# Gates of a product-key expert layer spread over pairs of blocks, from pair 38 on, 8 and 4 tokens a pair

### Which function is being tuned?

```python
def peer_2(xn, w_q, sub_keys, u_tab, v_tab):
    q = (t @ w_q).reshape(n_tok, PEER_HEADS, 2, PEER_HALF)          # 8 heads
    sc = jnp.einsum("thpk,hpnk->thpn", q, sub_keys)                 # 128 keys a list
    s_top, i_top = lax.top_k(sc, PEER_TOPK)                         # 16
    cand = s_top[:, :, 0, :, None] + s_top[:, :, 1, None, :]
    cand_idx = i_top[:, :, 0, :, None] * PEER_NKEYS + i_top[:, :, 1, None, :]
    best, pos = lax.top_k(cand.reshape(n_tok, PEER_HEADS, kk), PEER_TOPK)
    idx = jnp.take_along_axis(cand_idx.reshape(n_tok, PEER_HEADS, kk), pos, axis=-1)
    g = jax.nn.softmax(best, axis=-1)
    ...
        act = jax.nn.gelu(jnp.einsum("phkd,pd->phk", u_tab[idx], tb))
        out = jnp.einsum("phk,phkd->pd", g * act, v_tab[idx])
```

### What does the change do?

The gates begin at pair 38 instead of 35. A pair has three groups of four tokens, two ahead of its first block and one ahead of its second (before: two groups ahead of each block, four a pair), and so takes the 64 groups over 22 pairs instead of 16. ScalarE takes the exponentials ahead of pair 30 instead of 31. After the one-hots of a block VectorE makes the low part of the block after it, not of the block itself. `LOW_EVERY`, the assumed VectorE time after which a low part is put in, is 1.45 instead of 1.5.

```diff
-        TOP = 35
+        TOP = 38
+        GPP = 3
+
+        def gate_turns(p):
+
+            left = T // 4 - GPP * (p - TOP)
+            return (min(2, max(0, left)), min(1, max(0, left - 2)))
...
-                def down_pair(p, at=None, gate_turn=None):
+                def down_pair(p, at=None, turns=(0, 0)):
                     if p >= 2:
 
                         pe.wait_ge(S(f"act_done{l}"), more_pairs(at) + (p - 1))
                     for k in range(2):
-                        if gate_turn is not None:
-                            gates(gate_turn + k)
+                        for i in range(turns[k]):
+                            gates(GPP * (p - TOP) + k * turns[0] + i, 2 * GPP * 3 * at[0] if at else 0)
                         down_block(down_block_no(l, p), p, k, at)
...
+                def gates(g, extra=0):
+                    half = g % 2
+                    pe.wait_ge(S(f"onehot{l}"), extra + (g + 1))
+                    if g >= 2:
+                        pe.wait_ge(S(f"g_evac{l}"), extra + (g - 1))
+                    for k in range(4):
+                        last = mm(PS[half][:, k * P:(k + 1) * P], onehot[0][half][:, k * P:(k + 1) * P],
+                                  onehot[1][half][:, k * P:(k + 1) * P], start=True, stop=True)
+                    last.then_inc(S(f"g_ps{l}"), 1)
...
                 for p in range(TOP, TOP + 4):
-                    down_pair(p, None, 2 * (p - TOP))
+                    down_pair(p, None, (2, 1))
                 with pe.Fori(0, 2) as q:
                     for p in range(TOP + 4, TOP + 10):
-                        down_pair(p, (q, 12), 12 * q + 2 * (p - TOP))
+                        down_pair(p, (q, 12), (2, 1))
                 for p in range(TOP + 16, PAIRS):
-                    down_pair(p)
+                    down_pair(p, None, gate_turns(p))
...
-                with act.Fori(0, 4) as q:
+                with act.Fori(0, 3) as q:
                     for p in range(6, 12):
                         down_pair(p, (q, 12))
-                for p in range(30, TOP - 4):
+                for p in range(24, TOP - 8):
                     down_pair(p)
                 for tt in range(TT):
                     act.wait_ge(S(f"gate_sub{l}"), tt + 1)
                     A_(tv[:, tt, :, :], tv[:, tt, :, :], ACT.Exp).then_inc(S(f"gate_exp{l}"), 1)
-                for p in range(TOP - 4, TOP):
+                for p in range(TOP - 8, TOP):
                     down_pair(p)
...
-            LOW_EVERY = 1.5
+            LOW_EVERY = 1.45
...
-                lows_to(max(lows, 2 * (TOP - 4)))
+                lows_to(max(lows, 2 * (TOP - 8) + RING))
                 for tt in range(TT):
                     dve.wait_ge(S(f"gate_exp{l}"), tt + 1)
...
-                for it in range(T // 8):
-                    gates(it)
-                    lows_to(2 * TOP + it + 1)
+                g = 0
+                for p in range(TOP, PAIRS):
+                    for k in range(2):
+                        for _ in range(gate_turns(p)[k]):
+                            gates(g)
+                            g += 1
+                        lows_to(max(lows, min(2 * PAIRS, 2 * p + k + 2)))
                 lows_to(2 * PAIRS)
```

More of the change, by code:

```diff
@@ L997, in down_pair, with gates @@
                     act.dma_start(dst, wf[:, p % 2, :]).then_inc(S(f"z_out{l}_{p % 2}"), 16)
[L999 to L1005, removed]
+                def gates(g, extra=0):
+                    act.wait_ge(S(f"g_ps{l}"), extra + (g + 1))
+                    t0 = extra * 4 + g * 4
+                    dst = G[:, :, t0:t0 + 4] if isinstance(extra, int) else G[:, :, ds(t0, 4)]
+                    A_(dst, PS[g % 2][:, :].rearrange("p (t i) -> p i t", t=4), ACT.Copy)\
+                        .then_inc(S(f"g_evac{l}"), 1)
                 for p in range(6):
                     down_pair(p)
-                with act.Fori(0, 4) as q:
+                with act.Fori(0, 3) as q:
                     for p in range(6, 12):
                         down_pair(p, (q, 12))
-                for p in range(30, TOP - 4):
+                for p in range(24, TOP - 8):
                     down_pair(p)
@@ L1436, in peer @@
                              tv[:, tt, :, 0:1].to_broadcast([P, PH, TOPK]), ALU.subtract))
-                    assert lows <= 2 * (TOP - 4) + RING
+                    assert lows <= 2 * (TOP - 8) + RING
                     link(v.tensor_copy(tv[:, tt, :, :], pick[:, tt, 2, :].rearrange("p (h k) -> p h k", h=PH)),
@@ L1475, in peer, with gates @@
                                        PS[2 + tt][:, 0:3 * P].rearrange("p (a t) -> p a t", a=3)), f"pickT_ready{l}")
[L1478 to L1489, removed]
-                dve.wait_ge(S(f"x_out{l}"), 16)
-                for it in range(T // 8):
-                    gates(it)
-                    lows_to(2 * TOP + it + 1)
+                def gates(g):
+                    half = g % 2
+                    if g >= 2:
+                        dve.wait_ge(S(f"g_ps{l}"), g - 1)
+                    for k in range(4):
+                        t = g * 4 + k
+                        TS(onehot[0][half][:, k * P:(k + 1) * P], iota, selT[:, 0, t:t + 1], None,
+                           ALU.is_equal)
+                        last = TS(onehot[1][half][:, k * P:(k + 1) * P], iota, selT[:, 1, t:t + 1],
+                                  selT[:, 2, t:t + 1], ALU.is_equal, ALU.mult)
+                    last.then_inc(S(f"onehot{l}"), 1)
+                dve.wait_ge(S(f"x_out{l}"), 16)
+                g = 0
[5 more added lines that the diff above has]
+                        lows_to(max(lows, min(2 * PAIRS, 2 * p + k + 2)))
                 lows_to(2 * PAIRS)
```

### What does the profiler show before the change?

How to read it: one execution, slowest core, us unless ns; L and a number is a source line. 1 busy time by engine, 2 the same in 40 slices (tenths; PEclk the granted TensorE clock), 3 DMA queues, 4 the chain that set the end, 5 groups by cost and what they waited for, 6 DMA issues and landing times.

```text
span 2196.7 us, 38104 instructions
## 1 busy us (share of the span) xinstructions
PE 2074.8 (94%) x13939; PEld 1914.1 (87%) x13939; DVE 1614.4 (73%) x3208; ACT 1000.8 (46%) x1305; POOL 82.4 (4%) x47
## 2 busy tenths in 40 slices
PE   3878899999999999999999999999899999999997
PEld 2765799998999988888889999999899998888886
DVE  7965548997997466666669866689899946666665
ACT  1343035444544444444446544444444444444443
POOL 2570000000000000000000000000000000000000
PEclk6886999999999999999999999999999999999999
DMA  7440747765445777777754555677544476777774
GB/s 284 183 163 29 244 145 228 236 216 187 132 142 178 239 241 241 240 239 240 243 176 154 183 163 166 202 231 226 189 150 141 144 252 228 241 241 243 241 241 148
DMA packets 135022, 440.04 MB, mean 200 GB/s; under 512 B 14976, under 2 KB 15232, under 8 KB 131072
## 3 DMA queue, kind: packets, MB, share of 16 engines
q1 hardware_dynamic: 117056, 406.06, 56.5%
q10 hardware_dynamic: 17856, 32.51, 4.0%
HBM read 402.86 MB, written 35.65 MB: 200 GB/s over the span
## 4 chain that ended last, share of the span: by engine, by line
PE 80%; DVE 13%; DMA 2%; ACT 2%; issue 2%; POOL 0%; SPq 0%; ACTq 0%; DVEq 0%
PE ps L506 24%; PE ps L508 23%; PE ps L507 23%; PE ps L726 4%; DVE arena L1184 2%; DVE ring_lo L345 2%; DVE xT L1487 1%; PE ps L647 1%; DVE xT L1485 1%; DVE arena L1227 1%; DVE arena L1458 1%; DVE arena L1454 1%; DMA ring<-in_down 1%; ACT ring_hi L339 1%; PE ps L703 1%
## 5 line engine op out<-in xcount | busy, mean ns | idle before, releaser
L339 ACT ACTIVATE ring_hi<-ring 128x1024 fp32r<-128x1024 f32 x632 | 668.8, 1059 | 746.5 <-PE ps L508 475.7
L345 DVE TENSOR_TENSOR ring_lo<-ring,ring_hi 128x1024 fp32r<-128x1024 f32 x608 | 756.1, 1248 | 334.9 <-ACT ring_hi L339 332.1
L506 PE MATMUL ps<-h_hi,ring_lo 128*128 128x256 f32 x2816 | 808.2, 287 | 37.8 <-DVE ring_lo L345 16.2
L507 PE MATMUL ps<-h_lo,ring_hi 128*128 128x256 f32 x2816 | 795.0, 282 | 0.0
L508 PE MATMUL ps<-h_hi,ring_hi 128*128 128x256 f32 x2816 | 794.8, 282 | 0.0
L506 PEld LDWEIGHTS ps<-h_hi,ring_lo 128*128 128x128 f32 x2816 | 536.6, 191 | 48.7 <-issue 31.0
L507 PEld LDWEIGHTS ps<-h_lo,ring_hi 128*128 128x128 f32 x2816 | 536.7, 191 | 0.4 <-issue 0.2
L508 PEld LDWEIGHTS ps<-h_hi,ring_hi 128*128 128x128 f32 x2816 | 536.3, 190 | 0.0
L508 PE MATMUL ps<-ring_hi,w_hi 128*128 128x512 f32 x1024 | 398.4, 389 | 0.0
L507 PE MATMUL ps<-ring_lo,w_hi 128*128 128x512 f32 x1024 | 398.4, 389 | 0.0
L506 PE MATMUL ps<-ring_hi,w_lo 128*128 128x512 f32 x1024 | 398.3, 389 | 0.0
(11 more groups left out here) (245 smaller groups left out, 1434.8 us busy)
## 6 DMA issues: line engine op xcount, KB each, us to landing
ring<-in_down SPq DMA_DIRECT2D x256, 512.0 KB, 4.3
ring<-in_up SPq DMA_DIRECT2D x256, 512.0 KB, 3.6
ring<-in_w_in SPq DMA_DIRECT2D x80, 512.0 KB, 3.5
kept_z<-wf ACTq DMA_DIRECT2D x124, 256.0 KB, 3.3
xT<-kept_z SPq DMA_DIRECT2D x124, 256.0 KB, 4.0
arena<-in_w_ada SPq DMA_DIRECT2D x24, 1024.0 KB, 7.0
ring<-in_wq SPq DMA_DIRECT2D x32, 512.0 KB, 3.9
ring<-in_w_out SPq DMA_DIRECT2D x16, 512.0 KB, 3.9
```

The costliest lines, as they stand in the source:

```text
L339: nc.scalar.activation(ring_hi[:, part_slot(m), :], ring[:, slot(m), :], ACT.Copy).then_inc(S("high"), 1)
L345: ns.tensor_tensor(ring_lo[:, part_slot(n), :], ring[:, slot(n), :], ring_hi[:, part_slot(n), :].bitcast(fp32), ALU.subtract)\
L506: mm(psum, s_lo, m_hi, start=start, stop=False)
L507: mm(psum, s_hi, m_lo, start=False, stop=False)
```

### How long did it take before?

| | |
|---|---|
| median of 3 runs (range) | 2196.92 us (2196.42 to 2200.69) |
| the profiled execution, its span | 2198.53 us, 2196.7 us |
| TensorE matmul (PE) busy | 2074.8 us, 94% |
| TensorE weight load (PEld) busy | 1914.1 us, 87% |
| VectorE (DVE) busy | 1614.4 us, 73% |
| ScalarE (ACT) busy | 1000.8 us, 46% |
| chain that ended last | PE 80%, DVE 13%, DMA 2%, ACT 2%, issue 2% |
| low parts, 128x1024, L345 | x608, 1248 ns each |
| high parts, 128x1024, L339 | x632, 1059 ns each |

### What was expected?

TensorE's back-to-back down products set the end, so only its waits for VectorE can be won: 5 to 6 us at the exponentials plus about 4 in the gates, about 10 per table, 20 in all, giving 2177 us (2168 to 2188).

### What happened to the run time?

The kernel now needs 0.9% less time.

The changed kernel takes 2179.57 us (median of 4, 2179.04 to 2180.68); the kernel before, beside it, 2198.81 us (median of 4, 2196.42 to 2203.78). The ratio is 0.991, 95% interval 0.9891 to 0.993: faster by 0.9%, 19.2 us by the medians. The profiled execution has a span of 2177.6 us, 19.1 us less.

A forecast was written before the change was run, and what follows sets the result against it.

The forecast's parts named there:

- The exponentials: End of the picks, each expert table: VectorE idles 3.66 us for ScalarE's exponentials and TensorE runs dry; 5 to 6 us per table.
- the waits for low parts: At the exponentials: TensorE, needing 2.8 us for a block, runs dry for 3.5 to 4 us.
- the lower clock: Stretch where TensorE runs dry at the exponentials: granted clock falls to 0.91, costing another 2 us.
- The pace: Low parts before the exponentials end: with 1.45 for the pace, one or two more of these exist.
- The gates: Gates of each table: VectorE busy 20.00 of 20 us; with 12 tokens a pair TensorE should lead, giving about 4 us.
- the 0.14 us a step: Gates before the change: steps took 4.74 us against 4.60 not held up; 31 x 0.14 = 4.3 us.
- The low part one block ahead keeps the product from waiting behind the one-hots: Gates: making the low part one block ahead spares the product a wait behind the one-hots; no size of its own.
- The danger: Gates: two groups before one block, two one-hot buffers; TensorE waits 0.7 us a pair, 30 us lost, 2207 us; slower: 0.04.
- The later start: Gates: starting later only moves work of the same size; gates still end four pairs before the down products end.
- The sum: Both expert stages: exponentials and gates together give about 10 us per table, 20 in all.

### Why was the prediction right, and where it was not?

The prediction was 2177 us (2168 to 2188), faster; measured were 2179.57. The main cause is the wait of the exponentials. In the kernel before, VectorE ended the picks and then sat idle for 3.66 us until ScalarE had taken them, because ScalarE came to them only after a block whose load had to wait for VectorE's last low part but one. The chain of the kernel before shows this loop (start, us, what):

```profile
510.73 1.24 DVE ring_lo L345
512.12 3.32 DMA ring<-in_down
515.49 0.94 issue
516.43 0.59 ACT wf L991
...
517.43 1.27 ACT L1016
518.72 0.32 ACT arena L1016
519.07 0.30 DVE arena L1467
```

A low part frees the block whose place the load takes; behind the load ScalarE makes the high part (the time called issue) and a gelu, loads the table (517.43), and takes the exponentials; VectorE goes on at 519.07. Meanwhile TensorE ran out of low parts for 3.5 us at once and then ran part of a block at half the clock. Moving only the exponentials one pair earlier in the old kernel took this away in both tables and the time from 2200.37 to 2190.59 us, 9.8 us; putting exponentials and pace back in the changed kernel brought the idle back (3.52 us) and cost 9.6 us.

- **The exponentials, forecast at 5 to 6 us a table.** Right in mechanism and near in size: 4.8 us a table by the old kernel with only the exponentials moved (the two expert stages took 852.7 us instead of 862.3), 5.9 by putting exponentials and pace back. Of its two parts, the waits for low parts fell by 3.9 us in the first table (6.5 to 2.6), where 3.5 to 4 were forecast, and the lower clock, seen in the matmuls below, had cost about 1.5 us more, where 2 were forecast. What I had not seen is that the change does the same thing twice. With the exponentials alone put back to pair 31 VectorE had no idle (2181.98 us), with the pace alone put back to 1.5 it had none either (2178.84 us); only both together brought the stall back. The pace was not a small helper of the new place but a second cure: each moves the low part that ScalarE waits for two low parts ahead, 6.9 us, where 3.66 us of idle had to go.

- **The gates, forecast at about 4 us a table.** Right in mechanism: with 8 tokens a block put back VectorE is busy 20.00 of 20 us again, a step takes VectorE's own 4.76 us, and the kernel takes 2186.91 us; with 12 tokens a pair a pair takes 8.37 us, where 8.3 were forecast, and VectorE waits for TensorE 20 times in the first table's gates. The size was off: 2.7 us a table by the time from the transposes to the first weighing (210.5 against 207.8 us). The mis-sized term is the 0.14 us a step, for which I took 4.60 us as the step that nothing holds up. That was the first step of all; where TensorE leads throughout, a step takes 4.63 us, and 31 x (4.74 - 4.63) = 3.4 us. The other 0.7 us stays open.

- **"The low part one block ahead keeps the product from waiting behind the one-hots".** Wrong: with low parts made behind the one-hots of their own block again the kernel takes 2179.03 us and a pair 8.37 us, the same. VectorE needs about 7.7 us of the 8.37 and runs ahead of TensorE until the two one-hot buffers stop it, so that the low part is there in either order. It did not enter the sum.

- **The danger, that two groups ahead of one block with two buffers would make TensorE wait 0.7 us a pair.** It did not come, and no run shows the 0.7: the wait is on VectorE's side, 11.5 us in the first table's gates, at most 0.6 at a time.

- **The later start, counted at nothing.** It was not run alone. The changed kernel with 8 tokens a block put back still starts the gates at pair 38, and its expert stages took 850.6 us against 852.7 in the old kernel with only the exponentials moved, so that start, pace and order of the low parts together hold about 2.1 us, by one trace each.

- **The sum.** Forecast were 20 us in the two expert stages; they gave 17.1 (862.3 to 845.2 us). The other 2.0 of the 19.1 us between the two profiled spans lie outside them: the first stage began 2.7 us earlier, though the two kernels do the same up to there, and 0.7 was lost elsewhere. So the closeness of the time owes something to the scatter of the kernel before, whose own runs reached from 2196.42 to 2203.78 us.

What stays: 2.6 us of waits for low parts in the first table during the picks, where VectorE puts in one low part behind each 2.3 us operation (3.46 us a low part) and TensorE uses one block in 2.85 us.

### What carries over to other kernels?

Where two engines that run in order wait for each other through a chain (low part, load, high part, exponential, low part), look for the idle that the consumer has just once per stage; a step put one turn earlier can be worth more than a better schedule of the long loop, and two edits that both add distance can each cure it, as here, so undo the edits singly and together before giving one of them the credit. To balance a loop, compare what each engine needs per turn: 20.00 busy of 20 on the helper was the sign here that it led, and its own waits (VectorE for TensorE) the sign that it no longer did. Take the unhindered step from many turns, not from the first.

### What did the runs show of the hardware?

One wait of 3.5 us cost TensorE half its clock for a while. The chain of the kernel before, behind that wait:

```profile
522.11 0.39 PE ps L506
522.50 0.12 PE ps L507
...
523.09 0.21 PE ps L506
523.30 0.21 PE ps L507
...
526.29 0.21 PE ps L506
526.50 0.12 PE ps L507
```

The first matmuls after the wait are still 0.12 us apart, then 0.21 us from 523.09 to 526.50, then 0.12 again: 16 matmuls at 1.2 GHz that would have taken 0.12 each at 2.4 GHz, about 1.5 us. The granted clock of 0.91 from 520 to 540 us is this one stretch averaged over 20 us. In the changed kernel with exponentials and pace put back, a wait of 3.31 us did the same, but there the matmuls were 0.21 us apart nearly from the first on, so that the fall does not always come after work has resumed. The page "TensorE: Matmul & The Clock Gate" of the Trainium skill, section "Back-to-back issue gap", puts the gap between isolated matmuls on a cold array, one at the lower clock, at about N / 1.2 ns. Worked out from that, 213 ns is an estimate for 256 columns, and the 0.21 us of this trace agrees. The waits of up to 0.5 us in the picks left the clock at 1.00.

The other surprise is one of reading. The mean that the profile gives for the one-hots of L1487, the second of each token's two, was 535 ns before, and is 340 ns for the same instruction (L1492) in the changed kernel:

```profile
L1487 DVE TENSOR_SCALAR xT<-cst,selT 128x128 f32<-128x128 f32 x512 | 229.9, 535 | 0.0
```

```profile
L1492 DVE TENSOR_SCALAR xT<-cst,selT 128x128 f32<-128x128 f32 x512 | 173.8, 340 | 0.0
```

A token's two one-hots nevertheless follow the last token's by about 0.45 us in both (1607.08 to 1607.53 before, 557.11 to 557.57 after). The durations overlap; the busy time of these lines, 229.9 us before and 173.8 after, is no measure of what they cost, the start-to-start distance is. The spread of the gates is not what shortened them: in the old kernel with only the exponentials moved, whose gates are the old ones, the mean is 355 ns. Why they differ stays open.
